# GpSimd's order in a hybrid decoder layer: the rotation's sums ahead of the retention norm's powers and biases

## The edit

In every step of the loop GpSimd runs `rot(s)` ahead of `gnr_(s - 1)`; before, it ran `gnr_(s - 1)` first. Nothing is added or removed, the other engines' programs stay as they were, and the prologue keeps its order.

```diff
                 if s + 3 < G:
                     rs(s + 3)
-                if g < G:
-                    gnr_(g)
                 if s < G:
                     rot(s)
                 if g < G:
+                    gnr_(g)
                     yr(g)
                 if 0 <= c < G:
                     zr_(c)
```

## What the kernel has to compute

```python
h = rmsnorm(x, g_pre) * (1.0 + scale[:, None, :]) + shift[:, None, :]
proj = jnp.einsum('bsd,de->bse', h, w_in)
gu, gv, gg, rq, rk, rv, rg = jnp.split(proj, PROJ_SPLITS, axis=-1)
# gMLP, in chunks of 128 positions
v = group_layernorm(gv, ln_g)
y_gmlp = gu * (einsum('gts,bnsgd->bntgd', tril(w_s), v) + b_s) * silu(gg)
# retention: rotary, decayed scores inside a chunk, a state carried from chunk to chunk
q, k = rotary(rq, positions), rotary(rk, positions) * (Dh ** -0.5)
intra = einsum('bnhqk,bnkhe->bnqhe', scores(q, k) * decay_mask, v_r)
cross = einsum('bnqhd,bnhde,qh->bnqhe', q, states, q_decay)
y_ret = group_layernorm(intra + cross, gn_g) * silu(rg)
y = rmsnorm(concat([y_gmlp, y_ret]) @ w_out, g_post)
return x + gate[:, None, :] * y
# rotary: concat([x1 * cos - x2 * sin, x2 * cos + x1 * sin])
```

## Baseline

| | before |
|---|---|
| time, median of 3 runs | 667.13 us (667.11 to 667.98) |
| profiled execution, own time | 668.79 us |
| its span, slowest core (core 0) | 667.3 us |
| spans of the 8 cores | 661.2 to 667.3 us |
| mean granted TensorE clock, by core | 0.983 to 0.993 |
| TensorE matmul busy | 592.6 us (89%) |
| VectorE busy | 405.1 us (61%) |
| GpSimd busy | 374.0 us (56%) |
| ScalarE busy | 317.0 us (48%) |

### Profiler output for the unedited kernel

One profiled execution on the slowest core, in us unless ns is written; L12 is line 12 of the kernel. 1 busy time (PEld: TensorE's weight loads), 2 busy tenths in 40 slices (PEclk: granted clock), 3 DMA queues, 4 the chain that ended last, 5 costly groups with the idle time before them and its releaser, 6 DMA issues.

```text
span 667.3 us, 13071 instructions; the slowest of 8 cores (661.2 to 667.3 us)
## 1 busy us (share of the span) xinstructions
PE 592.6 (89%) x3466; PEld 288.4 (43%) x3466; DVE 405.1 (61%) x1234; ACT 317.0 (48%) x730; POOL 374.0 (56%) x502
## 2 busy tenths in 40 slices
PE   0179878999999999899999999999999999999975
PEld 0123434544444444444544444444444444445431
DVE  1036634866777666765686666766676668666544
ACT  2234146654445555555545455545555555544241
POOL 2135162556556666666666556666666667666640
PEclk9999888999999999999999999999999999999997
DMA  8999999452435444444334444344444432233324
GB/s 147 197 322 199 194 189 205 122 97 95 127 82 110 127 128 126 127 115 103 115 112 127 110 114 124 99 127 127 127 127 126 113 111 80 88 91 93 95 80 157
DMA packets 85614, 86.00 MB, mean 129 GB/s; under 512 B 63400, under 2 KB 68904, under 8 KB 85544
## 3 DMA queue, kind: packets, MB, share of 16 engines
q1 hardware_dynamic: 77528, 72.59, 38.9%
q0 software_dynamic: 8016, 12.58, 12.6%
HBM read 65.76 MB, written 16.78 MB: 124 GB/s over the span
## 4 chain that ended last, share of the span: by engine, by line
POOL 35%; PE 21%; DMA 17%; DVE 13%; issue 11%; ACT 2%; POOLq 1%; DVEq 1%; SPq 0%; ACTq 0%
DMA qkT<-qk 12%; POOL xb L325 6%; POOL qk L300 5%; POOL qk L299 5%; DMA stage<-w_ada 5%; DVE tmpz L961 5%; POOL vln L291 5%; POOL lnr L283 4%; POOL gnr L307 4%; PE pr L393 4%; PE p L393 3%; PE pq L393 3%; DVE lnst L866 3%; PE pq L454 3%; PE pq L461 2%
## 5 line engine op out<-in xcount | busy, mean ns | idle before, releaser
L393 PE MATMUL pr<-w_in_sb,hT 128*128 128x512 bf16 x760 | 175.1, 380 | 0.0
L706 ACT ACTIVATE vh<-pr,lnb,lnr 128x128 f32<-128x128 f32 x120 | 45.2, 458 | 190.1 <-POOL lnb L285 190.1
L393 PE MATMUL p<-w_in_sb,hT 128*128 128x512 bf16 x520 | 123.5, 381 | 0.0
L393 PE MATMUL pq<-w_in_sb,hT 128*128 128x512 bf16 x512 | 118.5, 385 | 1.6 <-DVE tmpz L961 1.4
L393 PEld LDWEIGHTS pr<-w_in_sb,hT 128*128 128x128 bf16 x760 | 73.2, 98 | 84.3 <-issue 3.6
L454 PE MATMUL pq<-w_out_sb,yT 128*128 128x512 bf16 x480 | 108.5, 379 | 0.0
L280 POOL TENSOR_TENSOR lnr<-lnmv,eps 128x4 f32<-128x4 f32 x32 | 6.4, 201 | 180.7 <-DVE lnmv L870 180.7
L952 DVE TENSOR_SCALAR zra<-zss 128x1 f32<-128x1 f32 x32 | 6.8, 214 | 134.1 <-ACT junk L740 134.1
L393 PEld LDWEIGHTS pq<-w_in_sb,hT 128*128 128x128 bf16 x512 | 48.8, 99 | 57.4 <-issue 4.8
L454 PEld LDWEIGHTS pq<-w_out_sb,yT 128*128 128x128 bf16 x480 | 46.9, 98 | 56.7
L393 PEld LDWEIGHTS p<-w_in_sb,hT 128*128 128x128 bf16 x520 | 47.7, 98 | 48.4 <-issue 0.8
(11 more groups left out here) (135 smaller groups left out, 855.0 us busy)
## 6 DMA issues: line engine op xcount, KB each, us to landing
xf<-x SPq DMA_DIRECT2D x32, 512.0 KB, 4.2
xb<-x SPq DMA_DIRECT2D x32, 512.0 KB, 3.3
out<-xb SPq DMA_DIRECT2D x32, 512.0 KB, 2.7
w_in_sb<-w_in POOLq DMA_DIRECT2D x10, 512.0 KB, 28.8
stage<-w_ada POOLq DMA_DIRECT2D x8, 512.0 KB, 13.8
stage<-w_ada POOLq DMA_DIRECT2D x2, 1024.0 KB, 53.0
xb<-w_in SPq DMA_DIRECT2D x3, 512.0 KB, 10.9
gp<-w_in SPq DMA_DIRECT2D x2, 512.0 KB, 14.4
```

The source lines that it names most:

```text
L393: ins = e.matmul(ps, lhsT=hT[c % 3][:, k, :], rhs=w_in[:, k, col0:col0 + 512], start=(k == 0), stop=(k == 7))
L706: ins = e.activation(out=vh[:, qs], in_=b_gv(c)[:, qs], func=AF.Identity, scale=lnr[c % 2][:, q:q + 1], bias=lnb[c % 2][:, q:q + 1])
```

## Timing with the edit

Run time went up by 8.3%.

| | before | after |
|---|---|---|
| time, median | 667.18 us (667.11 to 667.98, 4 runs) | 723.49 us (720.14 to 723.74, 4 runs) |
| ratio of after to before | | 1.0827, 95% interval 1.081 to 1.0844 |
| span of the slowest core | 667.3 us | 722.2 us (core 3) |
| spans of cores 0 to 3 | 661.2 to 667.3 us | 721.1 to 722.2 us |
| spans of cores 4 to 7 | 661.3 to 665.6 us | 715.4 to 716.3 us |

Spans, clocks and busy times are those of the profiled executions.

What follows compares the result with a forecast made beforehand. The prediction took a ring through several engines to bound each loop step, 18.05 us in the mean. With steps of about 19.4 us, 28 x (19.4 - 18.05) = 38 us more gave 705 us, range 684 to 716 us.

Steps and rivals of the forecast that it cites:

- the ring through the rotation and the transposed `qkT`: Loop through VectorE, GpSimd, the transposing DMA and TensorE's scores to the mask; without GpSimd's norm work, qkT about 1.8 us earlier.
- The late bias: Retention norm's bias on GpSimd, put behind the rotation's two sums of 1.265 us, 2.5 us; zra goes from 313.58 to 316.1 us.
- the 1.33 us of idle time: VectorE's idle time before the mask; claimed not to cover the delay, the mask moving from 317.58 to 318.35 us.
- A step becomes 19.4 us: Loop step shown, one of the longer ones: 18.69 + 0.75 = about 19.4 us.
- the new ring: Path of a loop step after the change; contains no DMA, so all steps become about 19.4 us.
- a mean of 18.05 us: Mean loop step before the change, over 28 steps between first and last rotation, 125.6 to 630.9 us.
- all of them become about that long: All 28 loop steps reach about 19.4 us: 28 x (19.4 - 18.05) = 38 us, giving 705 us.
- the forecast's 1.35 us a step: Predicted growth of each of 28 loop steps, from 18.05 to 19.4 us.
- The other side: Delayed squares absorbed, only earlier qkT counts: step 17.36 us, 19 us off, about 648 us; faster by over 0.2%: 0.10.

## Afterwards

### Why the prediction was right in its mechanism and too low in its size

The main cause: with the rotation's sums ahead of it, GpSimd delivers the bias of the retention's norm about 2.4 us later. ScalarE's fixed order holds back the squares of the output projection behind the normed output (`onb`), which needs this bias; VectorE's fixed order holds back the gMLP product and the mask behind the sum of those squares (`zra`); and the mask leads back to the rotation. This closes a ring of 19.34 us a step, where the regular steps before took 17.6 us (17.83 us in the mean of the 25 later ones). With the rest of the change kept, putting the squares ahead of onb in ScalarE's order brought the time from 723.49 to 662.2 us.

- *The norm leaves the ring through the rotation and the transposed `qkT`, which becomes some 1.8 us shorter.* Right. In the steps compared the rotation started 9.17 us behind the mask, and 11.01 us before the change, and the mask no longer waited for the scores. With the delayed squares out of the way as well, a step took 17.20 us, set by TensorE's own work, and the new order gained about 0.56%, 3.7 us (ratios to the kernel before of 0.9925, and 0.9981 with the old order and the squares ahead of onb).
- *The late bias passes through ScalarE's order into VectorE's, and the mask comes later than the 1.33 us of idle time before it can cover.* Right, link by link. In one step of the loop, compared before and after, VectorE's wait in front of zra went from 5.26 to 7.70 us. With zra moved behind the gMLP product the 25 later steps were back at 445.74 us in all (445.87 before, 484.71 in the change). With one of the two sums taken from in front of the norm, a step shortened by 1.24 us, which is that sum. The Trainium skill, page "PSUM — Partial Sum Buffer", section "Engine vs sequencer instructions", says that the queues of ScalarE, VectorE and GpSimd are strictly first in, first out. The trace agrees: in the step after the change onb waited 3.24 us for the bias, and the state's copy and the squares behind it in ScalarE's program started only after onb had started (321.35 us; 322.73 and 323.25 us), though the output projection that the squares read had ended at 320.81 us.
- *A step becomes 19.4 us.* Right for the 25 later steps: 19.39 us each in the mean (484.71 us), regular ones 19.34 us. This was not luck: the forecast followed the new ring from one mask through the late bias to the next, and the length of that path does not hang on how long the step was before.
- *28 steps grow from a mean of 18.05 us to 19.4 us, 38 us in all, and the time becomes 705 us.* Too low; here is the step that failed, "all of them become about that long". On cores whose clock stayed high the loop, 29 steps from mask to mask, grew by 51.4 us, not 38 (the parts outside it gave 3.3 us back). The mean of 18.05 us mixed the first four steps, which are longer, with the later ones. So the later 25 grew by 38.8 us (from 17.83 us each to 19.39; by the forecast's 1.35 us a step it would be 33.8 us), and the first four by 12.6 us (from 75.04 to 87.59 us; by the forecast's 1.35 us a step, 5.4 us). These four have another limit than the ring. In them TensorE makes the gate in the bank that onb is read from, and its matmuls wait for onb in TensorE's own order (3.43 and 3.44 us at two places, before the change 0.34 and 1.25 us) and run at a lower clock for some microseconds behind these waits. With the old order in these steps alone they took 75.31 us and the kernel 706.47 us.
- *Not foreseen: the clock.* In the profiled execution the granted clock of the four cores of one die stayed at 0.81 from 140 to 300 us, with steps of 20.6 us and more in place of 19.34, and these cores' spans were up to 6.8 us longer (722.2 against 715.4 us). It explains only a part of the miss: the one run of the changed kernel in which no core's mean clock was below 0.977 took 720.14 us, 3.4 us under the median and still above the upper edge of the range, 716 us.
- *The other side: the squares absorbed, 648 us.* It did not come about in the change itself. With the squares ahead of onb it did in the later steps (17.20 us, forecast 17.36), but the first four cost 88.38 us there too, so 662.2 us came out.

GpSimd's new wait of 59 us in front of its product with the gate looks like a cause, and was none: with the squares ahead of onb it was still 64.0 us, and the kernel took 662.2 us.

### What to carry to other kernels

When an instruction on a side engine is delayed, follow what stands behind its consumers in each engine's fixed order until it comes back to the delayed engine; the sum along that path is the new step, and a wait along it is harmless only if another ring is longer. Work that others wait for (here the squares) should stand ahead of work that may come late (here onb). Before multiplying the gain or loss of one step by the number of steps, look for the steps that do something more, and cost them by themselves.

### What the runs showed of the hardware that was not expected

In the profiled execution of the change, the four cores of one die ran part of the loop at a lower granted clock. Windows of core 3 (stretch in us, its length, TensorE busy and instructions, granted clock, DMA share, GB/s):

```profile
120.00:130.00 10.00, 6.58 (x43) 0.98 0.37 115
130.00:140.00 10.00, 10.00 (x104) 0.67 0.51 134
140.00:300.00 160.00, 158.09 (x748) 0.81 0.35 92
320.00:640.00 320.00, 287.63 (x1632) 1.00 0.43 106
```

The windows of core 4 in the same execution:

```profile
130.00:140.00 10.00, 9.43 (x102) 0.66 0.46 134
140.00:300.00 160.00, 141.12 (x772) 0.99 0.37 96
```

On both, TensorE had first stood waiting for onb in front of the gate's matmuls (3.42 and 3.43 us, up to about 130 us); the clock then fell to 0.50, its level of 1.2 GHz, from 130 to 135 us, which gives the means of 0.66 and 0.67 above. Core 4 was back at 1.00 (2.4 GHz) from 140 to 190 us and fell once more, to 0.68 from 195 to 200 us, behind its second wait of 3.44 us; core 3, and the three cores beside it, stayed at 0.81 until about 300 us. At 0.81 the 16 matmuls of a projection took 4.37 us instead of 3.61, and TensorE's own work filled the whole step (158.09 of 160 us busy). The kernel before had 1.00 on core 0 from 120 to 640 us. The Trainium skill, page "TensorE: Matmul & The Clock Gate", section "Seeing it yourself", names a state of 13/16 (81.2%) that takes the whole die. The 0.81 on all cores of one die and not on the other agrees with it in this execution. Other runs of the same kernel do not fit it: twice only two cores of a die had the mean clock of 0.942, with 0.977 to 0.984 on the two beside them, and once no core had it. The same section's advice to budget that rate for sustained dense matmul on all cores does not fit here either: between 320 and 640 us all eight cores of both kernels show 1.00. Why some cores stayed down after the wait and others did not remains open.
